# A hybrid decoder step on eight cores: queries, gates, branch outputs and output projection as plain fp32 matmuls on four column groups, with a 12-slot weight ring from the queries on

## The chip, the cores and the metric

The kernel runs on 8 cores of one Trainium2 chip, each core with its own share of the rows. The time is device microseconds of the slowest core, the median of several executions.

## What is computed

One inference step of a decoder layer for a prompt of 512 tokens and for 8 decode sequences of 4 tokens each (D = 1024, 8 heads of 64, convolution width 31, hidden width 2816). Cut to what matters:

```python
h = rms_norm(x, g_pre_mix)
proj = h @ w_in                                # [glu | q | k | v | gate_conv | gate_att]
u = glu[..., :512] * sigmoid(glu[..., 512:])
y = silu(layer_norm(depthwise_conv31(concat(conv_buf, u)) + b))
conv_d = y @ w_conv_out
att = stick_breaking(q, k_all, v_all, att_bias)   # k_all, v_all: cache pages, then the new rows
att_d = att @ w_att_out
merged = sigmoid(gate_conv) * conv_d + sigmoid(gate_att) * att_d
x = x + rms_norm(merged @ w_o, g_post_mix)
hf = rms_norm(x, g_pre_ffn) @ w_ffn_in
x = x + rms_norm((silu(hf[..., :2816]) * hf[..., 2816:]) @ w_ffn_out, g_post_ffn)
```

Outputs are the new x of both groups, the new K and V rows and the updated convolution buffers.

## The kernel before

Each core owns 64 prompt rows and the 4 rows of one decode sequence, 68 rows in all (OWN). It computes keys and values for the whole prompt window of 512 rows, since its queries look back, and everything else for its own rows (98 with the 30 rows of convolution history). All weights come from HBM in units of 1 MB (128 partitions x 2048 fp32): in the list UNITS the keys (units 0 and 1), the GLU halves (2 to 5), values (6, 7), queries (8, 9), gates (10 to 17), branch outputs (18 to 21) and output projection (22 to 25); then 24 units of the first FFN product (of these the last 8 are 768 KB) and 11 of the second.

Up to unit 25 each unit is worked in a split form. ScalarE casts the unit from w_raw to w_hi (L898), VectorE forms w_lo = w_raw - w_hi (L1111), and TensorE does three passes, high rows x high weights, low rows x high weights, high rows x low weights: 12 matmuls of 512 columns (L679). w_raw has 6 slots, w_hi and w_lo have 3 each. The load of unit u waits until unit u - 6 is split. The rows that are multiplied exist in a high and a low half too (hoH and hoL, acH and acL, mH and mL).

The FFN units are not split. They are multiplied as plain fp32 with 32 rows to each of the four column groups of the array: for the 64 prompt rows 8 matmuls (pair_pass, L790), for the sample rows, padded to 32, 4 more (L832, L857). Their ring has 12 slots, the 6 of w_raw and the memory of w_hi and w_lo (w_ext). Slots 6 to 11 open only when the output projection has ended.

The order of the work of TensorE, ScalarE and VectorE comes from one list (steps()): W is a split, U a unit's matmuls, and between the units stand small steps of the attention and the convolution. KT turns a page of cached keys, QT the queries, UT the GLU result; CV is four taps of the 31-tap convolution on VectorE (4 instructions a tap), so that there are 8 CV steps; PS is the score product of a pair of heads, whose sigmoid ScalarE makes and whose stick-breaking scan VectorE does; PT turns the weights, PO multiplies them with the values; YT turns the convolution's result and waits for its last tap (conv_done); YB and YL finish it; SC, SF, AT, PV, PN and SO are the sample rows' attention; M1, M2 and MT merge the branches; XI, XT and X1 are the residual and the transposed input of the FFN, which takes the norm's factor through a diagonal matrix (r_diag). Each engine runs its part in order, and waits on semaphores.

SyncE's queue issues all weight loads and, between them, the small loads and stores: state_t after unit 6, k_out after unit 12, v_out after unit 13 (behind a wait for the values), u_out after unit 20, gains and own rows after unit 23. GpSimd gathers the 16 pages of the key and value caches with indirect DMAs: 5 key pages early, 3 more when the first key pages are turned, then the 8 value pages.

## Time and profile before

| | |
|---|---|
| median of 3 runs | 259.91 us (259.12 to 262.24) |
| the profiled execution | 261.98 us |
| its span, first to last instruction, on core 2, the slowest | 260.2 us |
| spans of the 8 cores | 254.3 to 260.2 us |
| TensorE busy | 245.2 us (94%) |
| VectorE, ScalarE busy | 140.2 us (54%), 112.9 us (43%) |
| splits among these: L1111 x24 on VectorE, L898 x48 on ScalarE | 54.8 us, 47.9 us |
| DMA | 70.93 MB, 273 GB/s over the span |

A busy share says how long an engine's instructions ran, not whether the end waited for them. Whether a stage is limited by TensorE's own work, by weights that have not landed or by another engine is read from the gaps in its timeline and from what ended them. The span leaves out some 1.8 us of the execution's time.

### The profile page before, as it was taken

The numbers are of one execution on the slowest core, as the hardware profiler recorded it, in microseconds if no ns is written. First come the engines' busy times: TensorE is split into PE (matmuls) and PEld (weight loads), VectorE is DVE, ScalarE is ACT, GpSimd is POOL, SyncE is SP. The second block draws the span as 40 slices with busy tenths as digits, with TensorE's granted clock in tenths as the row PEclk, the third lists the DMA queues.
The fourth block names the chain that finished last, engine by engine and source line by source line (L and its number), as shares of the span: only waits on it lengthen the run. The fifth ranks groups of instructions, "written<-read, shape, count | busy, mean of one in ns | idle before, by whom it ended". The sixth has DMA issues, their size and how long they took to land.

```text
span 260.2 us, 4191 instructions; the slowest of 8 cores (254.3 to 260.2 us)
## 1 busy us (share of the span) xinstructions
PE 245.2 (94%) x1704; PEld 140.6 (54%) x1704; DVE 140.2 (54%) x263; ACT 112.9 (43%) x187; POOL 31.8 (12%) x24
## 2 busy tenths in 40 slices
PE   7799799999999899999999999999999999998991
PEld 6799697786866555576555564332333333222320
DVE  0579396899999999999799824002101201200003
ACT  1788667632228889997463821322001103200011
POOL 0000053000003898600000000000000000000000
PEclk9799979999999999999999999999999999999997
DMA  6999999998003999998699999999999999999202
GB/s 135 258 262 285 346 337 333 343 327 226 20 0 97 294 305 324 350 374 316 153 231 373 324 343 331 343 344 338 334 314 333 327 309 343 338 351 354 126 4 62
DMA packets 15083, 70.93 MB, mean 273 GB/s; under 512 B 2956, under 2 KB 3852, under 8 KB 8536
## 3 DMA queue, kind: packets, MB, share of 16 engines
q1 hardware_dynamic: 13784, 66.47, 78.8%
q0 software_dynamic: 1280, 4.20, 5.1%
q8 instruction: 13, 0.21, 0.3%
q14 instruction: 6, 0.05, 0.1%
HBM read 69.73 MB, written 0.93 MB: 272 GB/s over the span
## 4 chain that ended last, share of the span: by engine, by line
PE 61%; DMA 23%; SPq 5%; ACT 5%; issue 2%; DVE 2%; DVEq 0%; ACTq 0%
PE ps L790 16%; PE ps L679 14%; DMA w_raw<-w_units 12%; DMA w_ext<-w_units 11%; PE ps L633 11%; PE ps L832 7%; PE ps L566 3%; SPq L513 2%; PE ps L583 2%; PE ps L857 2%; ACT w_hi L898 2%; SPq L512 2%; PE ps L742 1%; PE ps L732 1%; ACT L889 1%
## 5 line engine op out<-in xcount | busy, mean ns | idle before, releaser
L1111 DVE TENSOR_TENSOR w_lo<-w_raw,w_hi 128x2048 fp32r<-128x2048 f32 x24 | 54.8, 2285 | 11.9 <-ACT w_hi L898 11.9
L898 ACT CAST w_hi<-w_raw 128x1024 fp32r<-128x1024 f32 x48 | 47.9, 1052 | 15.1 <-PE ps L633 7.4
L1190 DVE SCALAR_TENSOR_TENSOR yc<-uT,params,yc 128x98 f32<-128x98 f32 x120 | 28.2, 313 | 0.0
L1304 DVE SCALAR_TENSOR_TENSOR hid<-ps,small,silu_f 128x256 f32<-128x256 f32 (+3 forms) x10 | 4.5, 456 | 39.6 <-ACT silu_f L1082 38.7
L790 PE MATMUL ps<-w_ext,hf 128*32 128x512 f32 (+1 forms) x192 | 23.4, 541 | 0.0
L790 PE MATMUL ps<-w_raw,hf 128*32 128x512 f32 (+1 forms) x192 | 22.1, 576 | 0.3 <-DVE hf_s L1284 0.3
L1337 POOL DMA_INDIRECT pages<-cache_k,idx x8 | 13.0, 1629 | 63.0 <-DVE idx L1165 33.2
L1082 ACT ACTIVATE silu_f<-ps,small 128x256 f32<-128x256 f32 (+1 forms) x8 | 3.6, 460 | 39.3 <-PE ps L790 38.6
L679 PE MATMUL ps<-w_hi,hoH 128*68 128x512 f32 (+1 forms) x56 | 16.9, 424 | 0.0
L566 PE MATMUL ps<-hH,w_hi 128*128 128x258 f32 x64 | 11.9, 313 | 4.7 <-ACT w_hi L925 2.7
L679 PE MATMUL ps<-w_lo,hoH 128*68 128x512 f32 (+1 forms) x56 | 15.2, 394 | 0.0
L679 PE MATMUL ps<-w_hi,hoL 128*68 128x512 f32 (+1 forms) x56 | 15.2, 393 | 0.0
L1321 DVE TENSOR_TENSOR ogs<-ps,gys 64x512 f32<-64x512 f32 x1 | 0.7, 684 | 26.7 <-ACT junk L1094 26.7
L832 PE MATMUL ps<-w_ext,hf_s 128*32 128x512 f32 (+1 forms) x96 | 14.5, 542 | 0.0
L790 PEld LDWEIGHTS ps<-w_ext,hf 128*32 128x32 f32 x192 | 6.6, 109 | 12.9 <-issue 12.7
L790 PEld LDWEIGHTS ps<-w_raw,hf 128*32 128x32 f32 x192 | 6.2, 110 | 12.9 <-issue 12.9
L790 PE MATMUL ps<-w_raw,a_p 128*32 128x512 f32 x96 | 12.1, 597 | 1.1 <-DMA w_raw<-w_units 1.1
L566 PEld LDWEIGHTS ps<-hH,w_hi 128*128 128x128 f32 x64 | 10.0, 214 | 5.0 <-ACT hH L923 2.9
L832 PE MATMUL ps<-w_raw,hf_s 128*32 128x512 f32 (+1 forms) x96 | 12.6, 575 | 0.0
L1337 POOL DMA_INDIRECT v_pages<-cache_v,idx x5 | 12.4, 2471 | 1.5 <-issue 1.5
L566 PE MATMUL ps<-hL,w_hi 128*128 128x258 f32 x64 | 11.6, 309 | 0.0
L1151 DVE SCALAR_TENSOR_TENSOR hL<-xT,params,hH 128x516 fp32r<-128x516 f32 x8 | 6.0, 753 | 9.9 <-ACT hH L923 9.9
(217 smaller groups left out, 391.1 us busy)
## 6 DMA issues: line engine op xcount, KB each, us to landing
w_raw<-w_units SPq DMA_DIRECT2D x40, 1024.0 KB, 17.8
w_ext<-w_units SPq DMA_DIRECT2D x11, 1024.0 KB, 26.6
w_ext<-w_units SPq DMA_DIRECT2D x6, 768.0 KB, 24.9
xT<-x_t SPq DMA_DIRECT2D x8, 258.0 KB, 7.2
w_raw<-w_units SPq DMA_DIRECT2D x8, 256.0 KB, 8.0
w_raw<-w_units SPq DMA_DIRECT2D x2, 768.0 KB, 26.2
gpost<-g_post SPq DMA_DIRECT2D x1, 272.0 KB
xo<-x_own SPq DMA_DIRECT2D x1, 272.0 KB
```

What stands on the lines that cost most here:

```text
L512: sp.dma_start(xT[:, k], xt_v[:, k]).then_inc(s.ld_x[k], 16)
L513: sp.dma_start(w_raw[:, k // KU, k % KU], unit_v[k // KU, :, UC * (k % KU):UC * (k % KU) + UC]).then_inc(s.ld_piece[k], 16)
L566: last = pe.matmul(ps[:, 2 * m + half, 0:HT], w[:, k // KU, k % KU, P * m:P * m + P], h[:, k, HT * half:HT * half + HT], start=(k == 0 and ...
L633: last = pe.matmul(ps[0:width, V_BANKS[t], :], h[:, k, c0:c0 + width], w[:, (U_V + j) % SPL, kk], start=(k == 0 and q == 0), stop=(k == KD ...
L679: last = pe.matmul(ps[0:n, b, :], rows_[:, k0 + kk, r0:r0 + n], w[:, u % SPL, kk], start=(first and q == 0 and kk == 0), stop=(done and q ...
L790: done = pe.matmul(ps[r0:r0 + 32, bank, 0:width], x_p[:, k, 32 * half:32 * half + 32], w[:, col[m]:col[m] + width], start=first, stop=last)
L832: done = pe.matmul(ps[32 * i:32 * i + 32, banks[2], 0:widths[i]], hf_s[:, k], w[:, cols[i]:cols[i] + widths[i]], start=first, stop=last)
L898: act.copy(w_hi[:, u % SPL, k0:k1], w_raw[:, u % RAW, k0:k1]).then_inc(s.hi_done, 1)
L1111: dve.tensor_tensor(w_lo[:, u % SPL, 0:nk], w_raw[:, u % RAW, 0:nk], w_hi[:, u % SPL, 0:nk], ALU.subtract).then_inc(s.lo_done, 1)
L1151: dve.scalar_tensor_tensor(out=hL[:, k], in0=xT[:, k], scalar=g_mix(k), in1=hH[:, k], op0=ALU.mult, op1=ALU.subtract)\
L1190: tap = dve.scalar_tensor_tensor(out=yc[:, k], in0=uT[:, k, w:w + NY], scalar=dw(k, w), in1=yc[:, k], op0=ALU.mult, op1=ALU.add)
L1337: return pool.indirect_dma_start(out=out, out_offset=None, in_=cache, in_offset=bass.IndirectOffsetOnAxis(ap=idx[:, j:j + 1], axis=0))
```

## The change

From the queries on nothing is split any more. Units 8 to 25 hold the same weights in another layout and are multiplied like the FFN: prompt rows with pair_pass, sample rows with quad_pass (four column ranges beside each other). A query unit is 4 x (4 matmuls of 256 columns, 4 of 128); a gate unit is one k-tile of 2048 columns (8 + 4 matmuls of 512). Branch outputs: 4 units, first the convolution's part of the prompt rows over all four, then the attention's, then the sample rows. Output projection: the prompt rows over all 4 units, then the sample rows. In the first FFN product's first third the sample rows run three units behind the prompt rows (LAG = 3). The residual is laid out in halves for prompt (x1p) and sample rows (x1s), each with its own chain of norm, diagonal matrix and transposing matmuls. The eight filler matmuls of before (stay_warm) are gone.

The memory of w_hi and w_lo joins the ring: units 8 to 25 and the FFN share 12 slots. Units 14 to 19 are loaded when units 5, 6 and 7 are used, and from unit 20 on a unit waits for the one 12 before it.

The order is written out by hand instead of the step list. VectorE now does 24 taps, the scores of pair 0, 4 taps, the scores of pair 1, and the last 3 taps. The small loads and stores move from SyncE's queue to GpSimd's, where k_out, u_out and state_t stand ahead of the first value pages, and the first five value pages ahead of key pages 5 to 7. The constants grow from 436 to 692 columns (128 KB more), and the later load of 224 KB of further constants goes.

```diff
-UNITS = []
-for col in (COL_K, COL_B, COL_A, COL_V, COL_Q, COL_GC, COL_GC + UC, COL_GA, COL_GA + UC):
-    UNITS += [("in", 0, KU, col), ("in", KU, KU, col)]
...
+UNITS = [("in", k0, col) for col in (COL_K, COL_B, COL_A, COL_V) for k0 in (0, KU)]
+U_B, U_A, U_V, U_Q = 2, 4, 6, 8
+UNITS += [("q", 0, 0), ("q", KU, 0)]
+U_G = len(UNITS)
+UNITS += [("gate", k, 0) for k in range(KD)]
+UNITS += [("mix", k, 0) for k in range(KC)]
+UNITS += [("o", k, 0) for k in range(0, KD, 2)]
...
-        10: [("QT",), ("CV", 7), ("KT", 4), ("PS", 0)],
-        11: [("GE", 0), ("PS", 1), ("KT", 5)],
-        12: [("YT",), ("KT", 6), ("PT", 0), ("YN",), ("PS", 2)],
-        13: [("GE", 1), ("KT", 7), ("PT", 1), ("PS", 3)],
...
+LATER = [2, 3, 4, 5, 0, 1] + [x + j for j in (2, 0, 1) for x in (HI0, LO0)]
+SLOT = [u % RAW if u < U_Q else LATER[(u - U_Q) % N_SLOTS] for u in range(len(UNITS))]
+LOADS = [sum(SLOT[v] == SLOT[u] for v in range(2, u + 1)) for u in range(len(UNITS))]
...
+        FREED = {u: USED[u - N_SLOTS] for u in range(U_Q + N_SLOTS, len(UNITS))}
+        for j in range(SPL):
+            u = U_A + 1 + j
+            FREED[U_Q + RAW + 2 * j] = FREED[U_Q + RAW + 2 * j + 1] = USED[u]
...
-                if u == 6:
-                    sp.wait_ge(s.norm_l, KD)
-                    sp.wait_ge(s.sq_ready, KD)
-                    sp.dma_start(uT[:, :, NU - NT:NU - NT + HIST], state_t.rearrange("(k p) t -> p k t", p=P)).then_inc(s.ld_state, 16)
...
+                if u in FREED:
+                    sp.wait_ge(*FREED[u])
+                elif u >= RAW:
+                    sp.wait_ge(s.lo_done, lo_count(u - RAW))
+                width = 3 * UC if UNITS[u][0] == "ffi" and UNITS[u][2] == 2 else W_COLS
+                place = w_raw[:, u % RAW].rearrange("p k c -> p (k c)") if u < U_Q else ring[:, SLOT[u], 0:width]
+                sp.dma_start(place, unit_v[u, :, 0:width]).then_inc(s.loaded[SLOT[u]], 16)
...
+            def pair_pass(bank, x, w, cols, width, first, last):
+
+                for m in range(2):
+                    for half in range(2):
+                        r0 = TQ * m + PAD * half
+                        done = pe.matmul(ps[r0:r0 + PAD, bank, 0:width], x[:, PAD * half:PAD * half + PAD], w[:, cols[m]:cols[m] + width],
+                                         start=first, stop=last)
+                return done
+
+            def quad_pass(bank, parts, first, last, c0=0, open_groups=0):
+
+                for g, (x, w, width) in enumerate(parts):
+                    done = pe.matmul(ps[PAD * g:PAD * g + PAD, bank, c0:c0 + width], x, w, start=first, stop=last and g >= open_groups)
+                return done
...
+            def q_unit(j):
+                w = loaded(U_Q + j)
+                for kk in range(KU):
+                    k = KU * j + kk
+                    sample = [(ho_s[:, k], w[:, UC * kk + P * g:UC * kk + P * g + P], P) for g in range(GROUPS)]
+                    if k == KD - 1:
+                        quad_pass(Q_BANK, sample, False, False, QC)
+                    last = pair_pass(Q_BANK, ho_p[:, k], w, (UC * kk, UC * kk + QC), QC, k == 0, k == KD - 1)
+                    if k < KD - 1:
+                        last = quad_pass(Q_BANK, sample, False, False, QC)
+                last.then_inc(s.q_done if j else s.unit_used, 1)
+            def gate_unit(k):
+                w = loaded(U_G + k)
+                first, last = k == 0, k == KD - 1
+                for j in range(2):
+                    done = pair_pass(GATE_BANKS[j], ho_p[:, k], w, (D * j, D * j + UC), UC, first, last)
+                    if last:
+                        done.then_inc(s.gate_done, 1)
+                if first:
+                    pe.wait_ge(s.q_read, 2)
+                done = quad_pass(GATE_BANKS[2], [(ho_s[:, k], w[:, UC * g:UC * g + UC], UC) for g in range(GROUPS)], first, last)
+                done.then_inc(s.gate_done if last else s.unit_used, 1)
...
+            w_mix = [ring[:, SLOT[U_M + k]] for k in range(KC)]
+            pe.wait_ge(s.conv_ready, 1)
+            pe.wait_ge(s.gate_read, 1)
+            for k in range(KC):
+                loaded(U_M + k)
+                last = pair_pass(MIX_BANKS[0], swt[:, k], w_mix[k], (0, UC), UC, k == 0, k == KC - 1)
...
+            for n in range(6):
+                taps(n)
+            scores(0)
+            taps(6)
+            scores(1)
+            taps(7)
...
+            pool.wait_ge(s.own_cols, 4)
+            pool.wait_ge(s.sq_ready, KD)
+            pool.wait_ge(s.norm_l, KD)
+            pool.dma_start(uT[:, :, NU - NT:NU - NT + HIST], state_t.rearrange("(k p) t -> p k t", p=P)).then_inc(s.ld_state, 16)
+            pool.wait_ge(s.kt_normed, PAIRS)
+            pool.dma_start(k_out.rearrange("(m p) t -> p m t", p=P), kT[:, :, OWN0:T]).then_inc(s.kept, 16)
+            pool.wait_ge(*t_filled("UT"))
+            pool.memset(qbd[:], 0.0).then_inc(s.zeroed, 1)
+            pool.wait_ge(*t_emptied("UT"))
+            pool.wait_ge(s.ld_state, 16)
+            pool.dma_start(u_out.rearrange("(k p) t -> p k t", p=P), uT[:]).then_inc(s.kept, 16)
             pool.wait_ge(s.own_cols, 2)
...
+            for i in range(PG):
+                load_page(value_page(i), cache_v, VALUE_PAGES[i]).then_inc(s.value_loaded[i], 16)
+            for j in range(PG, PAGES):
+                pool.wait_ge(*t_filled(f"KT{j - PG}"))
+                load_page(pages[:, j - PG], cache_k, j).then_inc(s.page_loaded[j - PG], 16)
+            pool.wait_ge(s.v_read, 5)
...
+            pool.wait_ge(s.kept, 64)
+            pool.wait_ge(s.po_done, PAIRS)
+            pool.dma_start(go_p[:], g_mid[0:P]).then_inc(s.ld_gain, 16)
+            pool.dma_start(go_s[:], g_mid[P:P + 64]).then_inc(s.ld_gain, 16)
+            pool.dma_start(xo_p[:], x_own[0:P]).then_inc(s.ld_own, 16)
+            pool.wait_ge(*s_filled("PV"))
```

VectorE's order before, where the convolution's last taps stand (L1190; yc is the convolution, beta_p and left_p the scores of a pair):

```order
L1190 SCALAR_TENSOR_TENSOR yc<-uT,params,yc 128x98 x16
L1111 TENSOR_TENSOR w_lo<-w_raw,w_hi 128x2048
L1190 SCALAR_TENSOR_TENSOR yc<-uT,params,yc 128x98 x12
L1198 MEMSET left_p 128x1
L1200 TENSOR_TENSOR beta_p<-beta_p,consts 128x64
L1130 TENSOR_SCALAR left_p<-beta_p 128x512
L1133 SCALAR_TENSOR_TENSOR left_p<-left_p 128x512
L1134 TENSOR_TENSOR beta_p<-beta_p,left_p 128x512
L1111 TENSOR_TENSOR w_lo<-w_raw,w_hi 128x2048
```

VectorE's order in the changed kernel, from the start of the convolution to its normalization (y_tok):

```order
L1151 TENSOR_SCALAR yc<-uT,params 128x98 x4
L1154 SCALAR_TENSOR_TENSOR yc<-uT,params,yc 128x98 x92
L1135 MEMSET left_p 128x1
L1137 TENSOR_TENSOR beta_p<-beta_p,consts 128x64
L1125 TENSOR_SCALAR left_p<-beta_p 128x512
L1128 SCALAR_TENSOR_TENSOR left_p<-left_p 128x512
L1129 TENSOR_TENSOR beta_p<-beta_p,left_p 128x512
L1154 SCALAR_TENSOR_TENSOR yc<-uT,params,yc 128x98 x16
L1135 MEMSET left_p 128x1
...
L1154 SCALAR_TENSOR_TENSOR yc<-uT,params,yc 128x98 x12
L1209 RECIPROCAL small<-small 98x1
L1210 TENSOR_SCALAR y_tok<-ps,small 98x512
```

All 120 tap instructions (L1190) stood ahead of the first scores (4 more, L1187, open the convolution); now 92 do, 16 stand behind the scores of pair 0 and 12 behind those of pair 1.

TensorE's order before, from the score product of pair 0 (kT, qbd) to the key page after the turn of the convolution (yc):

```order
L732 MATMUL ps<-kT,qbd 128x512
L679 MATMUL ps<-w_hi,hoH 68x512 x4
L679 MATMUL ps<-w_hi,hoL 68x512 x4
L679 MATMUL ps<-w_lo,hoH 68x512 x4
L732 MATMUL ps<-kT,qbd 128x512
L583 MATMUL ps<-consts,pages 128x128 x4
L679 MATMUL ps<-w_hi,hoH 68x512 x4
L679 MATMUL ps<-w_hi,hoL 68x512 x4
L679 MATMUL ps<-w_lo,hoH 68x512 x4
L699 MATMUL ps<-consts,yc 98x128 x4
L583 MATMUL ps<-consts,pages 128x128 x4
L583 MATMUL ps<-consts,beta_p 128x128 x4
```

The same stretch of the changed kernel (w is the ring, ho_p and ho_s the plain fp32 rows):

```order
L559 MATMUL ps<-kT,qbd 128x512
L517 MATMUL ps<-w,ho_p 32x512 x8
L524 MATMUL ps<-w,ho_s 32x512 x4
L559 MATMUL ps<-kT,qbd 128x512
L471 MATMUL ps<-consts,pages 128x128 x4
L517 MATMUL ps<-w,ho_p 32x512 x8
L524 MATMUL ps<-w,ho_s 32x512 x4
L645 MATMUL ps<-consts,yc 98x128 x4
L471 MATMUL ps<-consts,pages 128x128 x4
L471 MATMUL ps<-consts,beta_p 128x128 x4
```

The small steps keep their places between the units; the three passes of a unit have become 8 + 4 matmuls.

GpSimd's queue before, from the first key pages on:

```order
L1337 DMA pages<-cache_k,idx 128x512 x5
L1344 MEMSET qbd 128x512
L1337 DMA pages<-cache_k,idx 128x512 x3
L1337 DMA v_pages<-cache_v,idx 128x512 x5
L1337 DMA pages<-cache_v,idx 128x512 x3
```

And in the changed kernel, up to the gains:

```order
L1316 DMA pages<-cache_k,idx 128x512 x5
L1325 DMA uT<-state_t 128x4x30
L1327 DMA k_out<-kT 128x4x68
L1329 MEMSET qbd 128x512
L1332 DMA u_out<-uT 128x4x128
L1316 DMA v_pages<-cache_v,idx 128x512 x5
L1316 DMA pages<-cache_k,idx 128x512 x3
L1341 DMA v_out<-v_tok 64x512
L1342 DMA v_out<-v_s 4x512
L1316 DMA pages<-cache_v,idx 128x512 x3
L1348 DMA go_p<-g_mid 128x512
```

The first five value pages have moved ahead of the last three key pages; five plain DMAs stand between the gathers, and six more (gains and own rows) behind them.

## Rows read from the trace of the kernel before

**Rows 1.** The page's 40 slices of 6.5 us: granted clock, DMA share, GB/s

```profile
PEclk9799979999999999999999999999999999999997
DMA  6999999998003999998699999999999999999202
GB/s 135 258 262 285 346 337 333 343 327 226 20 0 97 294 305 324 350 374 316 153 231 373 324 343 331 343 344 338 334 314 333 327 309 343 338 351 354 126 4 62
```

**Rows 2.** Timeline of TensorE, queries to FFN: start us, us, line, xrecords [idle before]

```profile
78.56 1.08 PE L679 MATMUL ps<-w_hi,hoH 128*68 128x512 f32 x4
...
81.33 1.03 PE L583 MATMUL ps<-consts,pages 128*128 128x128 f32 x8
...
90.22 1.12 PE L732 MATMUL ps<-kT,qbd 128*128 128x512 f32 x2 [0.75 <-issue]
...
98.03 0.60 PE L699 MATMUL ps<-consts,yc 128*98 128x128 f32 x4
...
127.30 0.95 PE L782 MATMUL ps<-consts,own_s 128*128 128x4 f32 x8
...
149.19 1.90 PE L715 MATMUL ps<-consts,xo 68*128 68x68 f32 x16
...
158.06 1.92 PE L790 MATMUL ps<-w_raw,hf 128*32 128x512 f32 x16 [0.33 <-DVE hf_s L1284]
...
160.63 1.93 PE L790 MATMUL ps<-w_raw,hf 128*32 128x512 f32 x16
```

**Rows 3.** Timeline of TensorE, the FFN's second third and its end

```profile
179.35 1.90 PE L790 MATMUL ps<-w_ext,hf 128*32 128x512 f32 x16
...
235.13 1.92 PE L790 MATMUL ps<-w_raw,a_p 128*32 128x512 f32 x16 [1.09 <-DMA w_raw<-w_units]
...
254.05 0.27 PE L879 MATMUL ps<-small,consts_m 64*64 64x1 f32 x2
```

**Rows 4.** Waits of TensorE's weight loads: in total, times, longest us

```profile
PEld ps L790 <- DMA w_raw<-w_units: 3.5, 3, 2.0
PEld ps L790 <- DMA w_ext<-w_units: 3.0, 4, 1.2
```

**Rows 5.** Timeline of VectorE around the last taps and the first scores

```profile
93.15 2.85 DVE L1190 SCALAR_TENSOR_TENSOR yc<-uT,params,yc 128x98 f32<-128x98 f32 x12
95.94 0.21 DVE L1200 TENSOR_TENSOR beta_p<-beta_p,consts 128x64 f32<-128x64 f32 x1
...
97.91 0.69 DVE L1134 TENSOR_TENSOR beta_p<-beta_p,left_p 128x512 f32<-128x512 f32 x1
```

**Rows 6.** Timeline of ScalarE, the sigmoid of the first scores

```profile
91.38 0.69 ACT L995 ACTIVATE beta_p<-ps,params 128x512 f32<-128x512 f32 x1 [0.61 <-PE ps L732]
```

**Rows 7.** Timeline of GpSimd: gathers of key pages

```profile
34.28 1.09 POOL L1337 DMA_INDIRECT pages<-cache_k,idx  x1 [33.21 <-DVE idx L1165]
...
40.86 0.95 POOL L1337 DMA_INDIRECT pages<-cache_k,idx  x1 [0.30 <-issue]
...
88.45 1.09 POOL L1337 DMA_INDIRECT pages<-cache_k,idx  x1 [0.30 <-issue]
```

**Rows 8.** The page's group of value page gathers: busy, mean ns

```profile
L1337 POOL DMA_INDIRECT v_pages<-cache_v,idx x5 | 12.4, 2471 | 1.5 <-issue 1.5
```

**Rows 9.** Issue to landing: all 16 gathers, then the one at 40.86 alone

```profile
DMA to landing us min/median/max: 9.0/10.3/12.5
...
DMA to landing us min/median/max: 11.6/11.6/11.6
```

**Rows 10.** Stretches of core 2: length, PE, PEld, DVE, ACT, POOL busy, clock, DMA, GB/s

```profile
29.00:32.00 3.00, 1.08 (x9) 0.87 (x8) 1.53 (x1) 2.98 (x9) 0.00 (x0) 0.98 0.97 333
32.00:34.00 2.00, 2.00 (x10) 2.00 (x11) 1.97 (x6) 1.99 (x6) 0.00 (x0) 0.50 1.00 369
34.00:36.00 2.00, 2.00 (x14) 2.00 (x13) 2.00 (x2) 1.84 (x5) 1.42 (x2) 0.68 1.01 350
```

**Rows 11.** The chain that ended last: the wait for unit 2 near the start

```profile
13.66 14.76 DMA w_raw<-w_units
```

More of the change, by code:

```diff
@@ new lines, in _ @@
+            mix_values(2)
+            mix_values(3)
+            b = s_bank("SF")
+            for g in range(1, GROUPS):
+                last = pe.matmul(ps[:, b, g - 1:g], later(g), left_s[:, 0:1], start=True, stop=True)
+            last.then_inc(s.s_done, 1)
+            pe.wait_ge(*t_emptied("AT"))
+            s_bank("PV")
+            for i in range(PAGES):
+                g, half = VALUE_PAGES[i] // GP, VALUE_PAGES[i] % GP
+                pe.wait_ge(s.value_loaded[i], 16)
+                pe.matmul(ps[ROWS * g:ROWS * g + ROWS, PV_BANK, :], wgt_s[:, half, ROWS * g:ROWS * g + ROWS], value_page(i),
+                          start=(half == 0), stop=(half == GP - 1 and g < GROUPS - 1))
@@ new lines, in _, with ffi_pairs @@
+            last.then_inc(s.t_done, 1)
+            o_sample(3)
+            def ffi_pairs(q, k):
+                w = loaded(U_FI + KD * q + k)
+                first, last = k == 0, k == KD - 1
+                widths = [2 * n for _, n in QUADS[q]]
+                cols = [sum(widths[:i]) for i in range(4)]
+                for j in range(2):
+                    done = pair_pass(f_banks(q)[j], hf_p[:, k], w, cols[2 * j:2 * j + 2], widths[2 * j], first, last)
+                    if last:
+                        done.then_inc(s.f_done, 1)
```

1561 lines of the change are left out of this document (731 added, 830 removed), and 4 rows, old and new, of the table after.

## The prediction

> **What bounds the kernel now.** I read the slices of the page first. DMA moves 330 to 350 GB/s almost everywhere, but stands nearly still in slices 10 to 12 (65 to 84 us: 20, 0 and 97 GB/s) and dips in 19 and 20 [rows 1]. From there to the end of slice 36 (240 us) it is full. So weights could be the limit of the FFN. TensorE's timeline says how much. Between the queries and the FFN it hardly waits: one unit's 12 matmuls and the next step stand 81.33 - 78.56 = 2.77 us apart, and the waits shown are 0.3 to 0.75 us [rows 2]. In the FFN a unit takes 160.63 - 158.06 = 2.57 us [rows 2], without gaps up to the last product; there one gap of 1.09 us is put down to a weight unit [rows 3]. The waits of the weight loads for DMA add up to 6.5 us [rows 4], but part of these lies under running matmuls. From the second third's start at 179.35 [rows 3], 8 units at 2.57, 8 narrower ones at 2.15 (1536 columns instead of 2048: a pair pass and a half less by 0.43) and 1.9 for the turned tiles lead to 219.1; from there to 254.05 [rows 3] are 34.9 us, where 11 units (28.3), turned tiles (1.2), the fold (1.0) and two units whose sample rows fill two column groups only (1.7) make 32.2. Of the 2.7 left over I count 2.0 as DMA. So TensorE's stream of instructions sets the end, DMA is a close second at the very end, and VectorE and ScalarE have room.
>
> **The change part by part**, as clock times of core 2.
>
> *Start.* 256 more columns of constants, 128 KB, stand in the queue ahead of unit 2, for whose landing the chain waits [rows 11]: 131 KB at 335 GB/s is +0.4 us. The two more VectorE copies into ho_p and ho_s (below 1 us) lie under the keys. Queries start at 78.96.
>
> *Units.* A gate, branch or output unit is the same 8 + 4 matmuls of 512 columns as an FFN unit, 2.57 instead of 2.77 us: -0.2 us. That is little: four column groups carry 32 rows each, where three passes carried 68. A query unit has 16 matmuls of 256 columns (1.72 us by the same pace) and 16 of 128. For the latter the pace would be 0.86 us if columns set it; if the weight loads do, as in the 8 matmuls of 68 columns that take about 0.22 us each (1.90 us for 16 records [rows 2]), much more. I take 1.26 for them, +0.2 us against before, with -0.2 and +0.8 as bounds, for each of two units. The splits that go (18 units, one third of VectorE's and ScalarE's work) were under TensorE and are worth nothing by themselves.
>
> *The convolution.* Here the change costs. From the queries' start to the first scores (L732) it was 90.22 - 78.56 = 11.66 us [rows 2]; with two query units and one gate unit +0.2: they start at 90.85. The sigmoid began 1.16 us after that (91.38 [rows 6]) and takes 0.69: 92.7. The first 24 taps are no trouble: 96 instructions at 2.85 / 12 = 0.2375 us [rows 5] are 23 us, so state_t, which now waits behind five gathers in GpSimd's queue, may land as late as 69 before it costs (they were through by 52.5, see below). But the other 28 instructions stand behind the scores. Scores of one pair take 97.91 + 0.61 - 95.94 = 2.6 us [rows 5]. So 92.7 + 2.6 + 16 x 0.2375 + 2.6 + 2.85 = 104.55 for the last tap. TensorE's turn of the convolution stood at 98.03, without a wait [rows 2]. It gets there at about 98.2 (90.85, two score products at 0.87, two gate units, a key page at 0.44): a gap of some 6 us, and behind it are queued all other units. That the splits are gone makes no difference: VectorE isn't short of time but of order.
>
> *Key page 5.* It was gathered before the value pages; now five stand ahead, behind the end of the values (79.1). A gather takes 1.09 us of GpSimd plus 0.30 [rows 7] where no split runs on VectorE; five of the value pages took 2.47 each [rows 8], the key page at 88.45, under taps, 1.09 [rows 7]. From 79 on there are no splits, so I take the short one: issued at 79.1 + 5 x 1.39 = 86.1. Landing takes 9.0 to 12.5 us [rows 9], so 95.1 to 98.6; but in a row of gathers the queue is slower than that: of the first five, issued 34.28 to 40.86, the last landed at 40.86 + 11.6 = 52.5 [rows 7, 9], 18.2 us after the first issue. With a sixth at about 2.5 us more I get 79.1 + 20.7 = 99.8. TensorE wants it at 95.2 (90.85 + 0.87 + 2.57 + 0.87), so it waits 4.6 us, then turns it (0.44) and does gate unit 2.
>
> *Clock.* After a gap of 1.9 us at 29.9 the granted clock was 0.50 from 32 to 34 and 0.68 to 36 [rows 10], about 3.3 us at 1.2 instead of 2.4 GHz: 1.65 us lost. This gap is longer, so I charge it once: 99.8 + 0.44 + 2.57 + 1.65 = 104.5, as late as the last tap. The convolution is turned at 104.55 instead of 98.03: **+6.5 us**.
>
> *The rest of the attention.* From that turn to the last small step (L782) and its 0.8 us it was 98.03 to 128.10 [rows 2]. The same steps follow, with five units 0.2 us shorter and a wait of 0.5 us gone, since ScalarE has no casts between: 28.5 us, to 133.05. +4.95 against before.
>
> *Branches and output projection.* Before 128.10 to 158.06, 29.96 us. Now: 1.3 wait for the first gate's sigmoid (ScalarE gets to it only behind the sample rows' copy); three branch groups at 3.44 = 10.3; turn of the prompt rows 0.44; output of the prompt rows 6.9; turn of the sample rows and own rows 4 + 4 matmuls of the L715 kind at 0.22 = 1.75; sample rows 3.44; a sum 0.4; the diagonal 0.87; the last evacuation 0.1. Together 25.5 us: the trailing sample rows cover most of the norm chain. The FFN starts at 158.55, **-4.45 us** in this stage. Gains and own rows are issued from 126 on by GpSimd and wanted at 150, twice the landing time: nothing.
>
> *First third of the FFN.* 179.35 - 158.06 = 21.3 before; now 8 units, 0.6 wait for the sample rows' sum, three sums 0.45, and 8 matmuls for the sample rows at 0.22: 23.4. The second third starts at 181.95, +2.6. Then 39.75 us as before.
>
> *Last product.* 20 units are loaded by 79 us instead of 14, and slots free with the gates; the 26 units open at 157 are 24 MB, 75 us at 335 GB/s: landed by 233, some 10 us ahead of need. The 2.0 us go. End: +0.6. The tail behind 254.05 is the same. Span 260.8, execution 262.6 against 261.98. That execution lies 2.07 us above the median; on the median I put the difference: 259.91 + 0.6 = **260.5 us**.
>
> **The rivals.**
>
> *Page 5 comes later.* If the gathers take 2.47 us again (+0.30), it is issued at 93.0 and lands by 105.5: the turn of the convolution slips to 110.2, 266 us. For it speaks the mean of five [rows 8], against it that the 1.09 one ran in the same stretch, while VectorE did taps and no split [rows 7]. The forecast's +6.5 holds to a landing at 99.8; each us beyond is one more, and from 104.4 the kernel is over 2% slower.
>
> *Page 5 comes early*, before 95.2: needs a landing in 9.1 us; 9.0 is the lowest of 16 [rows 9]. The gap then lies wholly ahead of the turned convolution, and the slow clock behind it: 262. The Trainium skill (DMA: Bandwidth & Descriptors, Anatomy of one DMA) fits one such transfer at 2.0 us plus its bytes at 436 GB/s. By that estimate 256 KB would land in 2.6 us, at 88.7, and this case, 262, would be the one; the rows show 9.0 to 12.5 and decide.
>
> *The clock stays low.* Behind the gap stand many short steps with small waits. Were it at 0.50 up to the next scores product of the samples (some 9 us of work), +7 us: 267. Against it: in the same ladder before, at 103 to 104 with a wait of 0.5, slices 15 and 16 show full clock [rows 1].
>
> *DMA waits were worth all of 6.5 us* [rows 4]: 4.5 us less, 256.
>
> *The convolution's gap doesn't come*, as if its last taps ran in VectorE's idle time: 254. The order excludes it unless the first scores start earlier.
>
> *The ring brings nothing*, the FFN still waits for weights: 262.5. Against it the 10 us in hand.
>
> **How the numbers follow.** Forecast (259 to 262) 0.50; early page 0.10; ring brings nothing 0.05; late page 0.12; clock 0.08; DMA worth more 0.10; no gap 0.05. Two per cent, which is about what this kernel's measurement tells apart, is 254.7 and 265.1. Faster: the gapless case, and a part of the 256: 0.08. Slower: the clock case and half of the late page, 0.13. Same 0.79. The range goes from the 256 case to just beyond the 2%, 255.5 to 265.5; outside lie the gapless case, the clock case and the worse half of the late page, under 0.2.
>
> **What would show it.** Right: TensorE idle 4 to 7 us around 95 to 104, ended by a key page and a tap (uT, yc) or nearly both; half clock behind it; FFN starts within 1 us of 158.6; no weight waits in the last product; DMA active at 65 to 79 us. Wrong: query units far from 2.98 us, a gather of key page 5 issued after 90, gains waited for at 150, or a weight wait past 220.

## The result and the profile after

The changed kernel takes 272.65 us (272.33 to 273.09, 4 runs) beside 261.08 us (259.12 to 263.57, 4 runs) for the one before: a ratio of 1.046, 95% interval [1.041, 1.052]. I had forecast 260.5 us, range 255.5 to 265.5; it is slower, outside the range, and in the class to which I had given 0.13. The profiled execution has a span of 271.0 us on core 0; cores 0 to 3 end at 268.9 to 271.0, cores 4 to 7 at 264.0 to 267.8. From the fifth experiment on, 42 of 48 executions of variants of the changed kernel (and 1 of 25 of the kernel before) had pairs of cores at a mean granted clock of 0.80 to 0.92 that ended some 15 to 40 us late; I don't know why, give times and ratios only of executions free of it, and read stages where a core had the full clock.

The slices of the page, which answer to [rows 1] (6.8 us each):

```profile
PEclk9689999999999999599999999999999999999998
DMA  6999999999969999544795499979999999996001
GB/s 84 338 299 325 343 343 323 318 233 324 334 190 334 305 351 326 200 154 158 218 270 155 140 261 363 311 294 288 311 297 306 342 317 341 352 329 255 2 0 58
```

The hole in the DMA's work at 65 to 84 us is gone and the last weights have landed before slice 37: the ring does what it was to do. But slice 16 (108 to 115 us) has the clock at 0.5, and from there to 156 us the DMA runs at about half its rate, since its loads are already made.

TensorE's timeline on core 0, from the second query unit to the FFN, which answers to [rows 2]:

```profile
78.47 0.64 PE L517 MATMUL ps<-w,ho_p 128*32 128x256 f32 x8
...
81.20 1.37 PE L471 MATMUL ps<-consts,pages 128*128 128x128 f32 x8
82.50 0.87 PE L517 MATMUL ps<-w,ho_p 128*32 128x256 f32 x6
...
85.17 0.29 PE L524 MATMUL ps<-w,ho_s 128*32 128x128 f32 x1 [1.03 <-issue]
...
90.32 1.09 PE L471 MATMUL ps<-consts,pages 128*128 128x128 f32 x8
...
95.79 1.13 PE L559 MATMUL ps<-kT,qbd 128*128 128x512 f32 x2 [0.75 <-ACT qs L995]
...
102.79 1.04 PE L524 MATMUL ps<-w,ho_s 128*32 128x512 f32 x8
109.47 1.09 PE L645 MATMUL ps<-consts,yc 128*98 128x128 f32 x4 [5.64 <-DVE yc L1154]
...
113.91 2.40 PE L517 MATMUL ps<-w,ho_p 128*32 128x512 f32 x16
...
140.61 1.05 PE L698 MATMUL ps<-consts,own_s 128*128 128x4 f32 x8
...
167.70 1.90 PE L517 MATMUL ps<-w,hf_p 128*32 128x512 f32 x16
```

Two things are to be seen. The second query unit takes 90.32 - 82.50 = 7.8 us where the first took 2.73, with idle time for which no semaphore answers ("issue"). And ahead of the turned convolution (L645) stands the gap that I had forecast, 5.64 us, ended by a tap. ScalarE and GpSimd of this core stood still in the same stretch:

```profile
86.70 1.07 ACT L912 COPY keysT<-ps 128x512 f32<-128x512 f32 x2 [7.36 <-remote]
```

```profile
86.94 0.94 POOL L1316 DMA_INDIRECT pages<-cache_k,idx  x1 [1.52 <-remote]
```

ScalarE's copy of the key page that TensorE began to turn at 81.20 starts at 86.70, after 7.36 us of idle time; on core 4, where the page was turned from 79.54, it starts at 80.24, after 2.55. So it is some 5 us late. GpSimd was idle for 1.52 us ahead of the gather of key page 5, where 0.30 is usual. Cores 1 to 3 show the same (ScalarE idle for 7.2 to 7.6 us, second unit 7.5 to 7.9 us). On cores 4 to 7 the second query unit takes 2.73 us, and another wait stands in its place; core 5:

```profile
94.44 1.12 PE L559 MATMUL ps<-kT,qbd 128*128 128x512 f32 x2
102.77 1.11 PE L471 MATMUL ps<-consts,pages 128*128 128x128 f32 x4 [7.20 <-DMA pages<-cache_k,idx]
103.81 3.64 PE L517 MATMUL ps<-w,ho_p 128*32 128x512 f32 x16
...
108.64 0.64 PE L645 MATMUL ps<-consts,yc 128*98 128x128 f32 x4
```

Key page 5, issued at 85.78 there, is turned at 102.77, and gate unit 2 behind it runs at half clock. The four cores wait 6.1 to 7.7 us for it. So both halves of the chip lose time, by different ways: the turned convolution stands at 107.6 to 109.5 us on cores 0 to 3 and at 105.0 to 108.8 on cores 4 to 7. Mending one way alone can't show much.

### The profile page after: what moved, and what is told of

The parts are those of the page before. It is cut to its first block, busy times and chain, and to the rows that moved or that the text cites. A ratio compares the mean times of both kernels' runs of the same rounds, so it can differ in the third digit from the quotient of the medians.

```text
span 271.0 us, 4679 instructions; the slowest of 8 cores (264.0 to 271.0 us)
## 1 busy us (share of the span) xinstructions
PE 250.9 (93%) x2003; PEld 129.4 (48%) x2003; DVE 98.7 (36%) x237; ACT 76.6 (28%) x151; POOL 25.3 (9%) x37
## 4 chain that ended last, share of the span: by engine, by line
PE 67%; DVE 16%; issue 10%; DMA 3%; ACT 2%; SPq 0%; DVEq 0%; ACTq 0%
PE ps L517 29%; PE ps L524 16%; DVE yc L1154 10%; PE ps L456 10%; DMA w_raw<-w_units 3%; PE ps L471 2%; DVE w_lo L1116 2%; PE ps L569 1%; PE ps L559 1%; DVE left_p L1128 1%; DVE kT L1193 1%; ACT w_hi L898 1%; PE ps L796 1%; PE ps L690 1%; PE ps L662 1%
## 5 line engine op out<-in xcount | busy, mean ns | idle before, releaser
L517 PE MATMUL ps<-w,hf_p 128*32 128x512 f32 (+1 forms) x384 | 45.3, 558 | 0.0
L524 PE MATMUL ps<-w,hf_s 128*32 128x512 f32 (+1 forms) x192 | 26.4, 558 | 0.0
L517 PEld LDWEIGHTS ps<-w,hf_p 128*32 128x32 f32 x384 | 12.3, 109 | 25.2 <-issue 23.9
L517 PE MATMUL ps<-w,ho_p 128*32 128x512 f32 (+1 forms) x192 | 23.0, 538 | 0.5 <-issue 0.3
L517 PE MATMUL ps<-w,a_p 128*32 128x512 f32 x176 | 22.6, 594 | 0.0
L1116 DVE TENSOR_TENSOR w_lo<-w_raw,w_hi 128x2048 fp32r<-128x2048 f32 x6 | 13.6, 2289 | 6.5 <-ACT w_hi L898 6.5
L524 PE MATMUL ps<-w,ho_s 128*32 128x128 f32 (+1 forms) x128 | 13.1, 434 | 1.6 <-issue 1.5
L524 PE MATMUL ps<-w,a_s 128*32 128x512 f32 x88 | 14.0, 593 | 0.0
L898 ACT CAST w_hi<-w_raw 128x1024 fp32r<-128x1024 f32 x12 | 11.8, 1058 | 1.1 <-DMA w_raw<-w_units 1.1
L503 PE MATMUL ps<-w_hi,hH 128*128 128x512 f32 (+1 forms) x40 | 11.0, 396 | 0.0
```

The source lines that it names most:

```text
L503: last = pe.matmul(ps[0:width, V_BANKS[t], :], h[:, k, c0:c0 + width], w[:, (U_V + j) % SPL, kk], start=(k == 0 and q == 0), stop=(k == KD ...
L517: done = pe.matmul(ps[r0:r0 + PAD, bank, 0:width], x[:, PAD * half:PAD * half + PAD], w[:, cols[m]:cols[m] + width], start=first, stop=last)
L524: done = pe.matmul(ps[PAD * g:PAD * g + PAD, bank, c0:c0 + width], x, w, start=first, stop=last and g >= open_groups)
L898: act.copy(w_hi[:, u % SPL, k0:k1], w_raw[:, u % RAW, k0:k1]).then_inc(s.hi_done, 1)
L1116: dve.tensor_tensor(w_lo[:, u % SPL], w_raw[:, u % RAW], w_hi[:, u % SPL], ALU.subtract).then_inc(s.lo_done, 1)
```

## The experiments

Line numbers in these kernels may be off by two. The kernel before was timed anew beside each group of runs; the changed kernel's 272.65 us stands beside its 261.08.

### The two orders, apart and together

```diff
-            for n in range(6):
-                taps(n)
-            scores(0)
-            taps(6)
-            scores(1)
-            taps(7)
+            for n in range(8):
+                taps(n)
+            scores(0)
+            scores(1)
```

> All eight tap groups stand ahead of the first scores on VectorE; nothing else is changed. Theory A (VectorE's order makes the gap of 5.64 us before the turned convolution on cores 0 to 3): VectorE was idle from 76.7 to 97.68 us there, the 28 instructions behind the scores take 28 x 0.24 = 6.7 us, so the last tap is done by 84 and the gap goes, with the 2.7 us lost at half clock behind it: cores 0 to 3 end 8 us earlier, 261 to 263. Cores 4 to 7 waited 6.1 to 7.7 us for key page 5 ahead of it, and keep that: 264 to 268 as before. Time 269 to 270. Theory B (the gap is made by key page 5 or by what follows it, the taps are only named): no core gains over 1 us, 272.6.

Measured: 272.65 us beside 259.85, ratio 1.051 [1.045, 1.058]. Nothing is gained: theory A's time missed. The gap made by the taps did go on every core. A wait for key page 5 took its place on cores 0 to 5, 6.2 to 11.3 us. On cores 6 and 7, where that wait was 1.7 us and nothing, ScalarE's query copies were late instead, and TensorE waited 6.5 and 5.9 us for them ahead of the first scores. The second query unit took 2.74 us on all eight cores. Core 0 in three rows, TensorE, GpSimd and VectorE:

```profile
103.59 1.11 PE L471 MATMUL ps<-consts,pages 128*128 128x128 f32 x4 [9.84 <-DMA pages<-cache_k,idx]
```

```profile
77.77 4.63 POOL L1314 DMA_INDIRECT v_pages<-cache_v,idx  x1 [24.23 <-PE ps L503]
```

```profile
59.89 21.62 DVE L1154 SCALAR_TENSOR_TENSOR yc<-uT,params,yc 128x98 f32<-128x98 f32 x93
```

The first gather takes 4.63 us instead of 1.02: it ends at 82.40, 0.89 us after the taps (59.89 + 21.62 = 81.51), and on all eight cores the difference is 0.90 within 0.02. The Trainium skill (SBUF — State Buffer, SBUF: two separate sides) says that VectorE, with two inputs in SBUF, and a GpSimd operation that reads SBUF take a shared pair of ports as an exclusive lock, and that the loser blocks. These eight gathers agree that the taps block a gather, and show it held through the whole rest of the row of taps, each only 0.24 us long; the gather of 1.09 us beside taps in [rows 7] doesn't agree. So this edit also issues key page 5 later.

```diff
-            for i in range(PG):
-                load_page(value_page(i), cache_v, VALUE_PAGES[i]).then_inc(s.value_loaded[i], 16)
             for j in range(PG, PAGES):
                 pool.wait_ge(*t_filled(f"KT{j - PG}"))
                 load_page(pages[:, j - PG], cache_k, j).then_inc(s.page_loaded[j - PG], 16)
+            for i in range(PG):
+                load_page(value_page(i), cache_v, VALUE_PAGES[i]).then_inc(s.value_loaded[i], 16)
```

> GpSimd gathers key pages 5 to 7 before the five value pages, and nothing else is changed. Theory A: on cores 4 to 7 the wait for key page 5 (6.1 to 7.7 us) goes, but the turned convolution then waits for the last tap, near 104.5, where it stood at 105.0 to 108.8: these cores gain 0.5 to 4 us. Cores 0 to 3, where that page had landed, keep the gap made by the taps and end at 269 to 271, so the time stays at 272.6 within 1 us. Theory B (the late page is the whole loss): 266 or less. A rival within A: the value pages, now later, are waited for at 135 us; they have 30 us in hand, so I expect none.

Measured: 270.07 us, ratio 1.039 [1.035, 1.044], 2.5 us less than expected. No core waits for a key page, and all eight show the gap ended by a tap, 5.6 to 7.0 us. The edit did more than was meant: on cores 4 to 7, the half that stalls on this chip, the second query unit took 3.7 to 3.9 us, with only two gathers beside it (core 5: 82.31 and 83.61 us), where a whole row cost 5 us.

> Taps first and key pages first together. Theory A: no core waits before the turned convolution. On cores 4 to 7 it stands at 97 to 99 us, on cores 0 to 3, which still have the second query unit of 7.8 us, at 103 to 104; half clock doesn't come. Cores 0 to 3 end at 262 to 263, cores 4 to 7 at 256 to 259: time 264 to 265, faster than the changed kernel by 3%, still slower than before by 1 to 1.5%, and what is left is the query unit's 5.2 us. Theory B (one of the two orders is the only cause): not better than the better of the two runs apart. If the slow query unit is tied to the gathers behind each other, it changes here; if not, it stays at 7.5 to 8 us on cores 0 to 3.

Measured: 262.48 us, ratio 1.012 [1.003, 1.021]. By the medians the edits brought 0 and 2.6 us apart and 10.2 together (by the ratios to the kernel before, nothing, 0.7% and 3.4%): whichever wait is left sets the turn of the convolution. It stood at 96.7 to 98.1 us on cores 0 to 3, with no wait between the first scores and it but 0.57 us for key page 5 on core 1; core 0 ends at 255.7:

```profile
94.00 1.92 PE L517 MATMUL ps<-w,ho_p 128*32 128x512 f32 x16
95.74 1.04 PE L524 MATMUL ps<-w,ho_s 128*32 128x512 f32 x8
96.71 0.64 PE L645 MATMUL ps<-consts,yc 128*98 128x128 f32 x4
```

On cores 4 to 7, which this time were the stalling half, it stood at 97.5 to 100.9; on core 5 ScalarE was idle for 4.4 us before the query copies, where 2.4 is usual, and TensorE waited for them. The second query unit took 2.74 us on all eight cores, since the last taps held the gathers back until 82.7 to 84.6 us, when at most 1.1 us of it was left. So a part of the 10.2 us is this third thing, the stall moved to where it costs less, and the expected 7.8 us for that unit missed.

### What holds up the instructions

```diff
+                if u == U_Q + RAW:
+                    sp.wait_ge(s.q_done, 1)
```

> SyncE loads units 14 to 19 only after the second query unit, so no weight traffic runs beside the query units (only GpSimd's gathers do). Theory C (the 5.2 us lost in the second query unit of cores 0 to 3 are TensorE's instructions being held up by the DMA traffic that the ring starts at 79 us): the unit takes 2.6 to 3.5 us on all cores, TensorE's steps behind it come 4 to 5 us earlier, but the last tap moves with the first scores, so 267 to 268.5. Theory D (the supply of instructions can't hold 128 in 2.6 us, whatever the traffic): 7 to 8 us on cores 0 to 3 as before, 272 to 273. The six units come about 10 us later, which the ring's margin of 10 us should cover.

Measured: 272.25 us, ratio 1.047 [1.041, 1.053]. With no weight load issued until it ended (4 GB/s on core 4 from 76 to 80 us, then the gathers' own traffic) the second query unit still took 7.9 to 8.5 us on cores 4 to 7 (2.73 on cores 0 to 3), and ScalarE was about 5 us late. Theory C falls. Core 4:

```profile
85.71 1.07 ACT L914 COPY keysT<-ps 128x512 f32<-128x512 f32 x2 [7.19 <-remote]
```

Next the row of gathers is moved, replaced, or TensorE's instructions are thinned out:

```diff
             pool.wait_ge(s.v_done, 5)
+            pool.wait_ge(s.q_done, 1)
```

> The changed kernel with one wait more: GpSimd's gathers (five value pages, then key pages 5 to 7) start only after the second query unit, so none runs beside it; the weight loads at 79 us stay. On the chip of the first four runs the slow die was that of cores 4 to 7 (second query unit 8 us, with the weights held back too). Theory E (a dense row of gathers holds up the instructions of the engines of one die: there TensorE, ScalarE and GpSimd all stall at 80 to 90 us): the second query unit takes 2.7 us on all eight cores, and unexplained stalls of 2 to 6 us turn up on one die behind it, at 86 to 98 us, in ScalarE's or TensorE's steps. Theory D (too many instructions of TensorE in too little time): the unit still takes 7 to 8 us on one die. Either way key page 5 is issued near 90 us instead of 86 and lands at 103 to 108: time 273 to 277.

Measured: 277.8 us in one execution, beside 260.99, just above what was expected; key page 5 was waited for 7.3 to 13.2 us. The second query unit took 2.74 us on all eight cores. On cores 0 to 3, the stalling half here, the first scores waited up to 1.8 us instead of 0.75, and before its second sigmoid, while the gathers ran, ScalarE was idle for 5.0 to 5.4 us instead of 3.1. The stall was there but smaller, and it had moved with the gathers (core 0):

```profile
96.89 0.69 ACT L918 ACTIVATE beta_p<-ps,params 128x512 f32<-128x512 f32 x1 [5.01 <-remote]
```

```diff
-                load_page(value_page(i), cache_v, VALUE_PAGES[i]).then_inc(s.value_loaded[i], 16)
+                pool.dma_start(value_page(i), cache_v[P * i:P * i + P]).then_inc(s.value_loaded[i], 16)
```

> The changed kernel, where the five value pages are brought by plain copies of five blocks of 128 cache rows, not through the page table (so the attention over the cache has other values); bytes, tiles, semaphores and order are the same. Theory E in its narrow form (it is the indirect gathers that hold up the instructions): no core shows a second query unit above 3 us before the key pages' gathers, and the slow die loses 0 to 2 us instead of 5. If any burst of small GpSimd transfers does it, the stall stays at 5 us on one die. Key page 5 is issued at 82 to 83 instead of 86, and lands by 95 to 98, so it is hardly waited for: time 267 to 270 in the first case (the gap made by the taps is left), 272 in the other.

No ratio. With the same bytes by plain copies the second query unit took 3.3 to 3.4 us on cores 0 to 3, 2.74 on the others, and ScalarE's first copy was on time; core 0:

```profile
80.17 1.07 ACT L912 COPY keysT<-ps 128x512 f32<-128x512 f32 x2 [2.55 <-PE ps L471]
```

The stall shrank from 5 to 0.6 us. Two gathers of key pages still stood beside that unit (80.41 and 81.73 us on core 0), as in the second experiment, so even the 0.6 need not be the copies'. Key page 5 was still waited for, 4.6 to 7.9 us, where I expected hardly any.

```diff
-                    if k < KD - 1:
+                    if k == 0:
                         last = quad_pass(Q_BANK, sample, False, False, QC)
```

> The changed kernel without six of the eight groups of sample rows in the query units (the sample rows' queries are left incomplete): 64 instructions of TensorE fewer in the first unit's span and as many in the second, each unit 1.7 to 1.9 us of columns. Theory D (TensorE's instructions come too slowly for the query units alone): on the slow die the second unit falls from 8 us to 2 to 4. Theory E (the dense gathers hold up all engines' instructions there): TensorE still stalls in that stretch, and ScalarE's copies of the key pages stand 4 to 7 us late as before; only the place of the stall moves. Time 267 to 270 by D, 270 to 272 by E.

Measured: 274.36 us in one execution, beside 260.99, over both theories. With 80 instead of 128 instructions (48 fewer in each unit; the expectation had counted 64) the second query unit still took 4.1 to 8.3 us on cores 0 to 3 and 2.08 on cores 4 to 7, and ScalarE's longest idle time ahead of its copies up to the first scores was 4.5 to 6.2 us on the former and 2.4 on the latter. From the start of the queries to the first scores it was 15.3 to 17.9 us on the former and 10.7 on the latter: 4.6 to 7.2 us lost, against 5.2 to 5.7 with all the instructions (17.2 to 17.7, and 12.0). Theory D, the rate of TensorE's own instructions, falls.

If the dense row does it, spacing must end it. Both orders put right, and each value page behind a step of TensorE:

```diff
+            pace = [t_filled("KT3"), USED[U_G], s_filled("PS0"), USED[U_G + 1], t_filled("KT5"), USED[U_G + 2], s_filled("PS2"), USED[U_G + 3]]
+            for i in range(PAGES):
+                pool.wait_ge(*pace[i])
```

> Both orders put right, and the eight value pages are not gathered in a dense row (one each 1.25 us) but each behind a step of TensorE, about 2.4 us apart from 85 to 102 us. Theory E (a dense row of gathers holds up the instructions of the engines on one die; there TensorE, ScalarE and GpSimd stalled together, and the stalls went where the gathers went): the stalls of 2 to 6 us at 84 to 98 us on the slow die go or fall under 1.5 us, all cores have the turned convolution at 96.5 to 99, and the time is 258.5 to 260.5, 2 to 4 us less than with both orders alone. Rival (any gather beside weight traffic does it, however spaced): 262 as with both orders alone. The last value page is issued at 102 and wanted at 120: no wait.

Every core had the second query unit at 2.74 us and the scores and the turned convolution without a stall. No ratio. The gathers were less evenly spaced than meant: the three key pages come first, and the first waits of the list are met at once, so that they stand in twos and threes 1.3 us apart with 2.3 to 2.7 us between the groups. Core 4, GpSimd's first gathers of value pages and ScalarE:

```profile
88.78 1.01 POOL L1314 DMA_INDIRECT v_pages<-cache_v,idx  x1 [0.30 <-issue]
90.10 0.97 POOL L1314 DMA_INDIRECT v_pages<-cache_v,idx  x1 [0.30 <-issue]
91.37 0.94 POOL L1314 DMA_INDIRECT v_pages<-cache_v,idx  x1 [0.30 <-issue]
93.72 1.24 POOL L1314 DMA_INDIRECT v_pages<-cache_v,idx  x1 [1.41 <-PE ps L524]
```

```profile
81.04 1.07 ACT L912 COPY keysT<-ps 128x512 f32<-128x512 f32 x2 [2.55 <-PE ps L471]
84.30 0.47 ACT L982 ACTIVATE q_p<-ps,small 128x256 f32<-128x256 f32 x1 [2.19 <-PE ps L517]
```

The counterpart holds all eight value pages until the second scores (93 us) and then gathers them densely:

> Both orders put right, and all eight value pages are gathered behind the second scores (93 us) in a dense row. Theory E: the stall moves with the row, to 94 to 106 us on the slow die, where TensorE's ladder of short steps and ScalarE's copies stand: the turned convolution stays near 97 but the steps up to gate unit 4 lose 2 to 5 us there, 261 to 264. Rival (the stall belongs to the time or place, the copies of the key pages and the second query unit, not to the gathers): stalls stay at 84 to 90. If the density doesn't matter, the same time as with paced gathers. The last pages land at 113 to 121, wanted at 120: up to 1 us of wait.

No ratio either. From the turned convolution to the last small step it took 30.2 to 34.3 us on cores 4 to 7 and 28.5 to 29.8 on cores 0 to 3, where 28.5 is the time without a stall. On core 5, at full clock, the row ran from 95.8 to 105.4, and the stalls went with it, in ScalarE (1.04 us is usual there) and in TensorE:

```profile
101.70 0.60 ACT L1009 ACTIVATE junk<-ps 98x512 f32<-98x512 f32 x1 [3.45 <-remote]
```

```profile
105.90 0.52 PE L471 MATMUL ps<-consts,pages 128*128 128x128 f32 x3 [2.16 <-issue]
```

> The kernel with both orders put right once more, so that the paced and the late gathers have it beside them on the same chip. It was 262.48 us (1.012 times before) on another chip; I expect 261 to 263.5, with stalls of 2 to 5 us in the steps at 84 to 98 us on one die and none on the other.

262.86 us in one execution, beside 263.18; ScalarE idle for 5.4 to 6.4 us before its second sigmoid on cores 5 to 7, 3.1 on cores 0 to 3. So in three profiled executions with the gathers spaced (the ninth, the thirteenth and the fifteenth kernel) TensorE stalled on none of 24 cores in this stretch, and ScalarE on one, by 0.8 us (core 3 of the thirteenth); with a dense row of gathers one half of the chip stalled in every one. It followed the row's place, its spacing and its kind, not the weight traffic and not TensorE's instruction rate. How long a row must be isn't shown: two gathers cost about 1 us in the second experiment, and groups of three nothing in the ninth. That it is the fetching of instructions that is held up, I infer: three engines idle at once, with no semaphore to wait for. No row bears it out: in the changed kernel's trace, from 78 to 90 us, the queue of instructions moved one block of 16 KB on core 0, which stalled, and one on core 5, which didn't. No run shows by what path, nor why only one half of a chip.

### The clock, the whole, the ring

```diff
             gate_unit(2)
+            for _ in range(6):
+                pe.matmul(ps[:, PO_BANK, :], ident, kT[:, 0, 0:UC], start=True, stop=True)
             pe.wait_ge(s.conv_done, KC)
```

> The changed kernel with key pages gathered first (which left a gap of 5.6 us before the turned convolution on every core), and in the gap six products of 128x512 that nobody reads, 5.2 us of work for TensorE. It prices the granted clock behind the gap. Theory (the clock falls because TensorE stands idle): the turned convolution starts at the same time within 0.3 us, the half clock behind it doesn't come, and the way from it to the last small step of the attention takes 28.5 us, as with both orders put right, not 30.5 to 31.1: 268 against 270.07 us. Rival (the half clock belongs to something else, as power or the time since the start): the same 30.5 to 31.1 us, 270.

271.79 us in one execution, beside 263.18, where 268 was expected: on its slowest core, 5, the queries began at 83.03 us, 5 us later than in the second experiment. On core 0 the filled stretch and the next six microseconds have the full clock (the columns are length, busy time of PE, PEld, DVE, ACT and POOL, clock, DMA share, GB/s):

```profile
97.00:103.00 6.00, 5.87 (x20) 2.20 (x12) 5.90 (x21) 0.09 (x1) 1.56 (x1) 1.00 0.98 333
103.00:109.00 6.00, 5.84 (x45) 3.05 (x46) 1.08 (x4) 5.03 (x12) 0.00 (x0) 1.00 1.01 341
```

The changed kernel, core 0, has in its gap and behind it:

```profile
103.60:109.40 5.80, 0.23 (x4) 0.00 (x0) 5.70 (x19) 0.00 (x0) 0.00 (x0) 0.89 0.98 324
109.40:114.00 4.60, 4.53 (x18) 3.01 (x22) 0.99 (x3) 3.27 (x8) 0.00 (x0) 0.50 0.53 220
```

From the turned convolution to the last small step it is 28.5 us with the gap filled, on all eight cores, and 140.61 - 109.47 = 31.14 on core 0 of the changed kernel: there idleness costs 2.6 us at half clock, beyond the gap. With the same order of gathers and the gap left open, in the second experiment, it is 29.8 to 31.4 us, so the price is 1.3 to 2.9 us from core to core.

> Both orders put right and the value pages spaced, once more, since the ratio of its first run can't be used (pairs of cores ran at a granted clock of 0.89 there; the others ended at 257 to 261 us). Theory: the instruction stalls, the gap and the late page were all that made the changed kernel slow; without them the branches and the output projection give 3 to 4 us, the FFN takes 1 to 2 us more, so it is 0 to 2 us faster than the kernel before: 0.992 to 1.0, 258.5 to 260 beside 260. Rival: a loss that spreads over all of it (the granted clock as a whole, or core to core spread) remains, and it is 1 to 2 us slower than before.

262.12 us in one execution, beside 263.75 (11 runs, 262.17 to 265.94): 0.6% less, and just under the lowest of these. With the gap, the late page and the stall gone the loss is gone. Whether this version is really faster than the one before stays open: it is one execution, and on two cores the last value page, now issued later, cost 1.4 to 1.6 us.

> The changed kernel itself, beside the spaced one on the same chip: 270 to 273.5. One die shows the second query unit or ScalarE's copies held up by 4 to 8 us, and the other the wait for key page 5 of 6 to 8 us; both show the gap before the turned convolution. If neither is so, what I ascribe to the gathers belongs to one chip.

No ratio; the chip is neither that of the first to fourth nor that of the fifth to eighth experiment, and the trace repeats the first: second query unit 7.5 to 7.8 us on cores 0 to 3, key page 5 waited for 6.5 to 8.4 us on cores 4 to 7.

For the ring, units 14 to 25 are loaded six ahead again, on the kernel with both orders and then on the spaced one:

```diff
+        for u in range(U_Q + RAW, U_FI):
+            FREED[u] = USED[u - RAW]
```

> Both orders put right (taps first, key pages first), and the weights of units 14 to 25 loaded only six units ahead, as before the change, so that the 12 slots count from the FFN on. It measures what the longer ring is worth, where the prediction had put 2.0 us in the last product. Theory A (the ring's lead is what removed the weight waits of the last product): waits of 1 to 3 us for weights come back past 220 us and the time is 264 to 265 against 262.5 with both orders put right. Rival: the waits do not come back, since the FFN's loads catch up: 262.5 within 0.7 us. A third: with less traffic beside the gathers the pages land earlier, and it is 0.5 to 1 us faster.

> The spaced kernel with units 14 to 25 loaded only six ahead, as before the change. With a dense row of gathers, core 0 lost 3.5 us between the FFN's start and the fold by this, with waits for weights of 0.2 to 0.6 us each past 220. Theory (the longer ring is worth 3 to 4 us here, since it ends these waits): 1.012 to 1.015 times the spaced kernel, 262 to 264. Rival (worth the 2.0 us of the prediction or less): 260 to 261.5.

The first took 268.92 us in one execution, beside 260.99; the second has no ratio. From the FFN's start to the fold it is 92.6 us on every core I read of the kernels with the long ring. Here it is 95.1 to 96.8 us on cores 0 to 3 of the first and 96.2 to 100.0 on cores 2 to 5 of the second, with 1.6 to 5.8 us of waits for weights. Core 0 of the first:

```profile
229.89 1.92 PE L519 MATMUL ps<-w,a_p 128*32 128x512 f32 x16 [0.61 <-DMA w<-w_units]
```

Up to the FFN that core is as in the third kernel (152.31 and 152.34). So the longer ring is worth 3.5 us on that core, 2.5 to 7.4 over all of these: more than the 2.0 us of the rival on every core, and on some more than the 3 to 4 of the theory.

## Why the prediction was wrong

**The start, the first query unit.** 78.96 forecast, 78.47 measured; 2.98 for the unit, 2.73 measured. The 128-column matmuls go at the pace of their columns, the end of my bounds that I hadn't taken.

**The second query unit: the step that failed.** I gave it 2.98 us, +0.8 at most, and it took 7.8 on half of the cores, which I had named as a sign of being wrong. My bounds asked what a matmul costs and not what stands beside it: in the kernel before, this stretch had an idle DMA up to 84 us [rows 1] and one gather, of a key page, on core 2 at 82.21 us. Moving the value gathers to 79 us, 1.25 us apart, is part of the change; I followed what it did to page 5 only. A stall of all engines beside a row of gathers was no term of the sum and no rival. The scores of pair 0 stood at 95.79 instead of 90.85, and since the last taps hang on them, the turn of the convolution at 109.47 instead of 104.55: **4.9 of the 10.2 us** between my span and the measured one.

**The order of the taps.** Right in mechanism and size. On cores 4 to 7, with the scores at 88.8 to 91.1, the last taps ended 13.6 to 13.8 us later (104.30 on core 5), as my 104.55 - 90.85 = 13.7.

**Key page 5.** Issue 86.1 forecast, 84.1 to 86.9 measured. Landing 99.8 forecast. On cores 0 to 3 it was there by 98.6 to 100.5; on cores 4 to 7 TensorE got it at 99.8, 102.8, 103.7 and 103.3. This is the second step that failed, by its size: 15.7 to 17.3 us from issue to use there, where the row that I took as measure [rows 7, 9] led to 13.7. Three of the four cores went half way to the rival "page 5 comes later". These cores end at 264.0 to 267.8, so even without the stall an execution would have taken some 269.6 us (267.8 and the 1.8 us that the span leaves out), over my range.

**The clock.** The direction was right; 1.65 us were charged, 2.6 measured. Behind the gap the steps from L645 to gate unit 3 take 4.44 us (113.91 - 109.47), and 2.31 in the third experiment (99.02 - 96.71); gate unit 3 itself gives the other 0.5.

**The rest of the attention.** 28.5 us forecast, 31.14 + 0.8 = 31.9 measured on core 0, **+3.4**: 2.6 of it is the clock, and 0.8 a term that I sized wrong: at full clock it is 28.5 + 0.8 = 29.3 us, so that of the 1.5 us I had hoped for only 0.7 came. A gate unit between small steps takes 2.71 us where 2.85 stood, 0.14 less and not 0.2, and a change of shape ahead of each gives 0.1 to 0.2 back. (The 1.65 us I had charged lay ahead of the convolution, hidden by the taps.)

**Branches and output projection.** 25.5 forecast, 167.70 - 141.41 = 26.3 measured, 3.7 less than before instead of 4.45. The trailing sample rows do cover the norm chain.

**The FFN.** First third 23.4 forecast, 24.5 measured, with one wait of 0.56 us for the sample rows' square. From there to the end 78.85 forecast, 271.0 - 192.19 = 78.8 measured: the waits of the last product are gone, and the 2.0 us counted for them are right against the kernel before: from the second third's start to L879 it is 264.88 - 192.19 = 72.7 us, and 254.05 - 179.35 = 74.7 there. With the short ring they would have been more in this kernel, some 3.5 us on core 0 of the eighth.

Sum of what missed on core 0: 4.9 + 3.4 + 0.8 + 1.1 = 10.2 us.

## What to carry to other kernels

When an edit moves a row of indirect transfers, look at what every engine does in that stretch, and try the row broken up. A wait that ends last hides the next one: two orders were worth 0 and 2.6 us apart and 10.2 together, so mend both before a verdict on either, and look whether an edit moved a third thing, as these moved the gathers. And where two halves of a chip wait for different things, read both, since the slowest core names only one of them.

## What was not expected of the hardware

- A dense row of gathers (one each 1.25 us) held up TensorE, ScalarE and GpSimd by 1 to 6 us on cores of one half, on each of the three chips of the experiments, and not on the other half. In groups of at most three with 2.3 to 2.7 us between them it cost TensorE nothing; as plain copies of the same bytes 0.6 us at most.
- A gather begun while VectorE runs taps ended 0.90 us after the last tap on eight cores of eight, 4.6 to 6.0 us after its start.
- A gap of 5.6 us costs 1.3 to 2.9 us more behind it; six products nobody reads take that away.
